# The sample tile of a decoder trunk: its low parts in the unused half of its stationary operand, two products a block instead of three

## The chip, the cores and the metric

The kernel runs on one core of one Trainium2 chip. The metric is the device time of one execution in microseconds: the median of the runs of one program. The profiled execution is one further run with its own time.

## The reference, cut to what matters

One inference step of a two-layer decoder trunk: layer 0 mixes with chunkwise retention plus memory attention, layer 1 with forgetting attention over a shared, paged K/V cache plus memory attention. Each layer ends in a gated feed-forward network with a causal convolution. There are 1024 prompt rows (one sequence) and 64 sample rows (8 sequences of 8 new tokens), model width 1024.

```python
def retention_mixer(a, w_in, w_out, mk, mv, S0, pos):
    z = a @ w_in
    ...
    return jnp.concatenate([r, m], axis=-1) @ w_out, S

def conv_ffn(a, w_up, cw, cb, w_down, buf):
    u = a @ w_up
    ...
    y = (jax.nn.gelu(gate, approximate=True) * val) @ w_down

def trunk(...):
    for layer in range(DEPTH):
        a = rmsnorm(h, p['g_mix_pre'][layer])
        ...
        h = h + rmsnorm(o, p['g_mix_post'][layer])
        f, buf = conv_ffn(rmsnorm(h, p['g_ffn_pre'][layer]), ...)
        h = h + rmsnorm(f, p['g_ffn_post'][layer])
```

The matrix products are the bulk of the work. Prompt and sample rows go through the same weights.

## The kernel before, in words

**Rows and parts.** The 1088 rows lie in nine tiles of 128 rows: tiles 0 to 7 are prompt rows, tile 8 (`PT`) holds the 64 sample rows and 64 rows of zeros. Every fp32 operand x is split into a high part (rounded by ACT to fp32r) and a low part (x minus high, made by DVE). A product a·w is three matmuls for each block k of 128 inner rows: a_lo·w_hi, a_hi·w_hi, a_hi·w_lo, all added in one PSUM bank. Where activations are stationary (project, mix_out, ffn_down), the matmul has 128 rows of one tile as its stationary operand and 512 weight columns as the moving one. So the sample tile costs as much as a prompt tile, though half of its stationary columns are zeros.

**Stages.** They run one after another, each a block with an instruction stream for each engine, kept in step by semaphores, with a barrier between stages: project (memory, then w_in_a: five chunks of 512 columns), attend_a, mix_out, ffn_up, ffn_down, project (w_kv: three chunks), queries, attend_b, and once more mix_out, ffn_up and ffn_down.

**project (L397).** For each chunk n: ACT splits the eight weight blocks (`split`, L456; from raw weights loaded by SP), DVE makes the low parts (L506, L510), PE runs over the nine tiles with 24 matmuls each (L541 to L543), ACT evacuates each bank (`evac`, L466, L468) and POOL stores it (L562). Tile t uses bank t, tile 8 uses bank 4. ACT's order is: split of chunk n, evacuation of tile 8 of chunk n - 1, evacuations of tiles 0 to 7. A weight block is overwritten once the last tile of the chunk has used it (`w_used`). In the first chunk the class `Rows` also normalises and transposes the rows (`hi` L293, `lo` L338).

**mix_out (L584).** For each of nine tiles in the order of `tiles`: transpose (`turn_c`, L774), split by ACT and DVE (L664, L720), 48 matmuls into two of four banks (`multiply`, L786 to L788), norm, residual, second norm (`stat_o` L668, `norm_o` L727 to L734, `stat_h` L675, `norm_h` L738 to L741), transpose back (`turn_n`, L796) and split (L685, L748). PE's order is multiply(i), turn_c(i + 2), turn_n(i - 1); turn_n waits for the norms of its tile.

**ffn_up (L1505).** Weights are stationary and rows are the moving operand (1088 of them), so padding costs nothing on PE (L1636). For each of 44 steps (22 a layer) the result y is split (L1581, L1622) and stored by POOL in tiles (L1675).

**ffn_down (L1686).** Two halves n of 512 output columns, nine tiles each: 18 items, 22 blocks of three matmuls each (L1881 to L1883). y_hi and y_lo of a tile are loaded by SP into one of two slots (`load_y`, L1734), for item i after item i - 2 has ended. SP's queue runs in order; among the y loads stand those of weights (`load_w`, L1728) and of residual rows (`load_x`, L1741). ACT keeps the first half (`keep_half`, L1773, L1776) and splits the weights of the second half before it keeps the last tile (L1769); after each item of the second half come the norms (`norm_o`, `norm_h`, and `tile` on DVE), with stores of h (L1794) and, in layer 0, h_n (L1803).

**queries (L1891)** begins with the gate logits (L2010 to L2012): three spans of 384 rows as moving operand.

The order of the load that the text follows:

```python
for i in range(2, len(items)):
    if i == TILES - 1:
        load_w(1, range(WS))
    load_y(i)
    if i == TILES:
        load_w(1, range(WS, W))
    if TILES + 2 <= i:
        load_x(i - TILES)
```

Of the kernel before, what the change touches and what calls it, by code (L numbers as in the profile page):

```python
# [63 lines left out]
DEPTH = 2  # L64
PAGE = 128
# [134 lines left out]

class Rows:
# [88 lines left out]
    def hi(self, act, t):  # L290
        for j in range(2):
            act.wait_ge(self.turned, 2 * t + j + 1)
            self.g.nc.scalar.activation(  # L293
                self.a[0][:, 4 * j:4 * j + 4, t * P:t * P + P],
                self.g.ps[:, self.bank(t, j), :].rearrange("p (k r) -> p k r", k=4), ACT.Copy).then_inc(
                    self.rows_hi_done, 1)
# [38 lines left out]
    def lo(self, dve, t):  # L335
        for j in range(2):
            dve.wait_ge(self.rows_hi_done, 2 * t + j + 1)
            self.g.nc.vector.tensor_tensor(  # L338
                self.a[1][:, 4 * j:4 * j + 4, t * P:t * P + P],
                self.g.ps[:, self.bank(t, j), :].rearrange("p (k r) -> p k r", k=4),  # L340
                self.a[0][:, 4 * j:4 * j + 4, t * P:t * P + P].bitcast(F32), ALU.subtract).then_inc(
                    self.rows_lo_done, 1)
# [54 lines left out]
def project(g, a, w, n_chunks, tiles, outs, silu=(), rows=None, gain=None):  # L397
# [16 lines left out]
    wg = g.sb("wg", [P, KD]) if gain is not None else None  # L414
    stored = [g.pool_sem(f"stored{s}") for s in range(S)]
# [9 lines left out]
    with nc.Block(no_gpsimd_drain=True) as block:  # L425
# [20 lines left out]
        def _(act):  # L446
# [11 lines left out]
            def evac(n, t):  # L458
                if t < T1:
                    act.wait_ge(z_done, n * T1 + t + 1)  # L460
                else:
                    act.wait_ge(w_used, n * KD + KD)
                need(act, stored[t % S], (n * US + t // S) * 16 * stores)
                cut = silu[n] if isinstance(n, int) and n < len(silu) else 0
                if cut:
                    nc.scalar.activation(z[:, t % S, :cut], g.ps[:, bank(t), :cut], ACT.Silu).then_inc(z_out, 1)  # L466
                if cut < NC:
                    nc.scalar.activation(z[:, t % S, cut:], g.ps[:, bank(t), cut:], ACT.Copy).then_inc(z_out, 1)  # L468
# [32 lines left out]
        def _(dve):  # L501
            def body(n):
# [16 lines left out]
            repeat(dve, n_chunks, body)  # L519

        @block.tensor
        def _(pe):
            def body(n):
                for t in range(tiles):
# [11 lines left out]
                    for k in range(KD):  # L536
# [4 lines left out]
                        nc.tensor.matmul(o, al, w_hi[:, k], start=(k == 0), stop=False)  # L541
                        nc.tensor.matmul(o, ah, w_hi[:, k], start=False, stop=False)  # L542
# [41 lines left out]
def mix_out(g, a, w_raw, loaded, w, w_next, cat, x, post_gain, pre_gain, h_out, tiles):  # L584
# [25 lines left out]
    a_hi, a_lo = a  # L610


    def product(i):
        return g.ps[:, 2 + 2 * (i % 2):4 + 2 * (i % 2), :].rearrange("p n c -> p (n c)")
# [7 lines left out]
    with nc.Block(no_gpsimd_drain=True) as block:  # L622
# [30 lines left out]
        def _(act):  # L653
# [6 lines left out]
            def hi_c(i):  # L660
                need(act, o_in, i - 1)
                for j in range(2):
# [2567 lines left out]
```

## Time and profile before

| | |
|---|---|
| median of 3 runs | 3417.69 us |
| lowest, highest | 3416.21, 3427.99 us |
| the profiled execution's own time | 3426.69 us |
| its span, first to last instruction | 3424.9 us |
| mean granted clock of TensorE | 0.951 |
| busy share of the span: PE, PEld, DVE, ACT, POOL | 91%, 76%, 38%, 29%, 10% |
| matmuls on PE | 19505 |

PE is TensorE's matmuls, PEld its loads of stationary operands, DVE the vector engine, ACT the scalar engine, POOL GpSimd; a q behind an engine's name marks its queue of DMA issues. A granted clock of 1.00 is 2.4 GHz, 0.5 is 1.2 GHz. "L541" is line 541 of the kernel. In a row of the timeline the first number is the start in the span, the second the length; brackets give the idle time before it and what ended it.

### The profile page before, as it was taken

The page shows a single profiled execution, that of the slowest core. Times are in us where ns is not written, and L with a number is a line of the kernel's source. Part 1 is how long each engine was busy: PE and PEld are TensorE (multiplying, and loading weights), DVE is VectorE, ACT ScalarE, POOL GpSimd, SP SyncE. Part 2 cuts the span into 40 slices and gives each one's busy share as a digit, 9 for nine tenths or more (in the row PEclk, how much of TensorE's full clock was granted, in tenths as well). Part 3 has the DMA queues.
Part 4 walks back from the last instruction along what each step waited for, and adds up shares of the span by engine and source line. Part 5 has one row for each costly group of instructions (what it writes and reads, how often), then busy time and mean ns, then how long its engine had stood idle before and what let it go on. Part 6 is the DMA issues. An engine that isn't in the chain of part 4 may idle for free. (4 is left out here: it accounts for less than half of the span.)

```text
span 3424.9 us, 52175 instructions
## 1 busy us (share of the span) xinstructions
PE 3128.2 (91%) x19505; PEld 2604.6 (76%) x19505; DVE 1317.0 (38%) x2470; ACT 995.9 (29%) x2141; POOL 337.6 (10%) x719
## 2 busy tenths in 40 slices
PE   6998879899999799979898998897698999996999
PEld 5886668899999678868793444443488999996887
DVE  3202655455555402220323444443244555553022
ACT  4312453222222302121123443442332222232020
POOL 0010220011111100001000111112101111110000
PEclk9998769999999899989998999998899999998999
DMA  5223443222322457831219998999732232325575
GB/s 200 89 81 111 153 170 112 104 95 87 104 78 92 150 218 293 281 148 73 86 46 353 343 360 322 347 352 335 264 135 89 78 104 78 104 72 215 205 276 203
DMA packets 206648, 599.99 MB, mean 175 GB/s; under 512 B 40753, under 2 KB 71858, under 8 KB 188290
## 3 DMA queue, kind: packets, MB, share of 16 engines
q1 hardware_dynamic: 169194, 489.76, 39.4%
q0 software_dynamic: 29280, 83.40, 7.6%
q10 hardware_dynamic: 7992, 24.41, 1.8%
q8 instruction: 113, 1.85, 0.2%
q14 instruction: 69, 0.57, 0.0%
HBM read 487.88 MB, written 109.59 MB: 174 GB/s over the span
## 5 line engine op out<-in xcount | busy, mean ns | idle before, releaser
L1636 PE MATMUL ps<-a_lo,ffn_up_w_hi 128*128 128x364 f32 (+1 forms) x2112 | 467.8, 330 | 8.7 <-DVE ffn_up_w_lo L1593 8.7
L1636 PE MATMUL ps<-a_hi,ffn_up_w_hi 128*128 128x364 f32 (+1 forms) x2112 | 467.1, 330 | 0.0
L1636 PE MATMUL ps<-a_hi,ffn_up_w_lo 128*128 128x364 f32 (+1 forms) x2112 | 467.1, 330 | 0.0
L1636 PEld LDWEIGHTS ps<-a_lo,ffn_up_w_hi 128*128 128x128 f32 x2112 | 367.8, 189 | 9.5 <-DVE ffn_up_w_lo L1593 9.5
L1636 PEld LDWEIGHTS ps<-a_hi,ffn_up_w_hi 128*128 128x128 f32 x2112 | 367.5, 188 | 0.0
L1636 PEld LDWEIGHTS ps<-a_hi,ffn_up_w_lo 128*128 128x128 f32 x2112 | 367.4, 188 | 0.0
L1881 PE MATMUL ps<-ffn_down_w_hi,ffn_down_y_lo 128*128 128x512 f32 x792 | 313.2, 395 | 54.0 <-DMA ffn_down_y_lo<-y_lo 29.2
L1882 PE MATMUL ps<-ffn_down_w_hi,ffn_down_y_hi 128*128 128x512 f32 x792 | 311.3, 393 | 0.0
L1883 PE MATMUL ps<-ffn_down_w_lo,ffn_down_y_hi 128*128 128x512 f32 x792 | 311.0, 393 | 0.0
L1573 ACT ACTIVATE ffn_up_up<-ps 128x364 f32<-128x364 f32 (+1 forms) x264 | 101.2, 457 | 587.0 <-PE ps L1636 587.0
L541 PE MATMUL ps<-project_w_hi,a_lo 128*128 128x512 f32 x608 | 240.4, 395 | 21.3 <-DVE project_w_lo L510 19.4
L1611 DVE TENSOR_SCALAR ffn_up_cp<-ffn_up_up,ffn_up_tp 128x1024 f32<-128x1024 f32 x88 | 71.5, 813 | 462.6 <-ACT ffn_up_us L1575 460.7
L542 PE MATMUL ps<-project_w_hi,a_hi 128*128 128x512 f32 x608 | 238.4, 392 | 0.0
L543 PE MATMUL ps<-project_w_lo,a_hi 128*128 128x512 f32 x608 | 238.2, 392 | 0.0
L1615 DVE SCALAR_TENSOR_TENSOR ffn_up_cp<-ffn_up_up,ffn_up_tp,ffn_up_cp 128x1024 f32<-128x1024 f32 x176 | 225.7, 1282 | 0.0
L1881 PEld LDWEIGHTS ps<-ffn_down_w_hi,ffn_down_y_lo 128*128 128x128 f32 x792 | 150.7, 190 | 90.1 <-DMA ffn_down_y_lo<-y_lo 52.5
L1883 PEld LDWEIGHTS ps<-ffn_down_w_lo,ffn_down_y_hi 128*128 128x128 f32 x792 | 150.5, 190 | 31.7
L1882 PEld LDWEIGHTS ps<-ffn_down_w_hi,ffn_down_y_hi 128*128 128x128 f32 x792 | 150.9, 191 | 30.7
L1828 DVE TENSOR_TENSOR ffn_down_w_lo<-w_raw,ffn_down_w_hi 128x512 fp32r<-128x512 f32 x88 | 55.4, 687 | 260.2 <-ACT ffn_down_w_hi L1769 260.2
L541 PEld LDWEIGHTS ps<-project_w_hi,a_lo 128*128 128x128 f32 x608 | 115.4, 190 | 45.4 <-DVE project_w_lo L510 19.4
L543 PEld LDWEIGHTS ps<-project_w_lo,a_hi 128*128 128x128 f32 x608 | 115.2, 190 | 24.2
L542 PEld LDWEIGHTS ps<-project_w_hi,a_hi 128*128 128x128 f32 x608 | 115.5, 190 | 23.4
(320 smaller groups left out, 4582.3 us busy)
## 6 DMA issues: line engine op xcount, KB each, us to landing
attend_b_kr<-in_cache_kt SPq DMA_DIRECT2D x256, 384.0 KB, 5.7
attend_b_vr<-in_cache_v SPq DMA_DIRECT2D x256, 384.0 KB, 6.3
ffn_down_y_hi<-y_hi SPq DMA_DIRECT2D x34, 1408.0 KB, 6.2
ffn_down_y_lo<-y_lo SPq DMA_DIRECT2D x34, 1408.0 KB, 10.4
w_raw<-in_w_up SPq DMA_DIRECT2D x44, 1024.0 KB, 7.6
y_hi<-ffn_up_y_hi POOLq DMA_DIRECT2D x44, 576.0 KB, 4.3
y_lo<-ffn_up_y_lo POOLq DMA_DIRECT2D x44, 576.0 KB, 8.4
w_raw<-in_w_down SPq DMA_DIRECT2D x44, 512.0 KB, 8.0
```

The lines of the kernel that those rows point to most:

```text
L541: nc.tensor.matmul(o, al, w_hi[:, k], start=(k == 0), stop=False)
L542: nc.tensor.matmul(o, ah, w_hi[:, k], start=False, stop=False)
L543: last = nc.tensor.matmul(o, ah, w_lo[:, k], start=False, stop=(k == KD - 1))
L1573: nc.scalar.activation(up[:, x, CW - 1 + c0:CW - 1 + c0 + cn], g.ps[:, 3 * x + j, 0:cn], ACT.Copy).then_inc(u_copied, 1)
L1611: nc.vector.tensor_scalar(out, src(0), tap(0), tap(3), ALU.mult, ALU.add).then_inc(tap0, 1)
L1615: nc.vector.scalar_tensor_tensor(out=out, in0=src(j), scalar=tap(j), in1=out, op0=ALU.mult, op1=ALU.add).then_inc(done, 1)
L1636: last = nc.tensor.matmul(g.ps[:, 3 * x + j, 0:cn], w, m[:, k, c0:c0 + cn], start=(k == 0 and n == 0), stop=(k == KD - 1 and n == 2))
L1828: V.tensor_tensor(w_lo[:, k], raw[:, i % WS, k % K2], w_hi[:, k].bitcast(F32), ALU.subtract).then_inc(w_lo_done, 1)
L1881: nc.tensor.matmul(o, yl, w_hi[:, k], start=(k == 0), stop=False)
L1882: nc.tensor.matmul(o, yh, w_hi[:, k], start=False, stop=False)
L1883: last = nc.tensor.matmul(o, yh, w_lo[:, k], start=False, stop=(k == KF - 1))
```

## The change

The 64 low parts of the sample tile are put into columns 64 to 127 of its a_hi, c_hi and y_hi. The product with w_hi then gives the high product in PSUM rows 0 to 63 and the low one in rows 64 to 127, and the product with w_lo adds the remaining term (and, in the lower rows, low times low). Two matmuls a block do it instead of three. Afterwards ACT copies rows 64 to 127 of the bank into SBUF, DVE adds them to rows 0 to 63, and the evacuation or norm reads the sum. In mix_out and ffn_down the tile order becomes 0 to 6, 8, 7. ffn_up stores y_lo for the eight prompt tiles only, and the low parts of the sample rows go into the free columns of y_hi. ffn_down loads y_hi alone for the sample tile, in two halves. The gate logits' third span shrinks from 384 to 320 columns, with a memset of the rest.

The diff, cut to its core:

```diff
+TILE_ORDER = (*range(PT - 1), PT, PT - 1)
...
 class Rows: def lo(self, dve, t):
+            outs = [self.a[1][:, 4 * j:4 * j + 4, t * P:t * P + R]]
+            if t == PT:
+                outs.append(self.a[0][:, 4 * j:4 * j + 4, TOK:ROWS])
+            for out in outs:
+                last = self.g.nc.vector.tensor_tensor(out, turned, hi, ALU.subtract)
+            last.then_inc(self.rows_lo_done, 1)
...
 project: def evac(n, t):
+                if fold and t == T1:
+                    nc.scalar.activation(z_low[NS:], g.ps[NS:, bank(t), :], ACT.Copy).then_inc(low_out, 1)
+                    act.wait_ge(sum_done, n + 1)
+                    R, src = NS, z_sum
...
+            def sum_parts(n):
+                dve.wait_ge(low_out, n + 1)
+                nc.vector.tensor_tensor(z_sum[0:NS], g.ps[0:NS, bank(T1), :], z_low[NS:], ALU.add).then_inc(sum_done, 1)
+            def step(n):
+                body(n)
+                if fold and not first(n):
+                    sum_parts(n - 1)
...
+            repeat(dve, n_chunks, step)
+            if fold:
+                sum_parts(n_chunks - 1)
...
+                        if fold and t == T1:
+                            nc.tensor.matmul(o, ah, w_hi[:, k], start=(k == 0), stop=False)
+                        else:
+                            nc.tensor.matmul(o, al, w_hi[:, k], start=(k == 0), stop=False)
+                            nc.tensor.matmul(o, ah, w_hi[:, k], start=False, stop=False)
                         last = nc.tensor.matmul(o, ah, w_lo[:, k], start=False, stop=(k == KD - 1))
...
 mix_out: def stat_o(i):
+                if i == SI:
+                    need(act, h_sum, i)
+                    nc.scalar.activation(low[NS:], banks(i)[NS:], ACT.Copy).then_inc(low_out, 1)
+                    act.wait_ge(sum_done, 1)
...
+            def sum_parts(i):
+                need(dve, n_turned, 2 * (i - 1))
+                dve.wait_ge(low_out, 1)
+                V.tensor_tensor(product(i), banks(i)[0:NS], low[NS:], ALU.add).then_inc(sum_done, 1)
...
+                        if i != SI:
+                            nc.tensor.matmul(o, c_lo[:, i % 2, k], w_hi[:, n, k], start=(k == 0), stop=False)
+                        nc.tensor.matmul(o, c_hi[:, i % 2, k], w_hi[:, n, k], start=(i == SI and k == 0), stop=False)
...
 ffn_up: DVE and POOL
-                    nc.vector.tensor_tensor(y_parts[1][:, u], y[:], y_parts[0][:, u].bitcast(F32),
+                    nc.vector.tensor_tensor(y_parts[0][:, u, TOK:], y[:, SEQ:], y_parts[0][:, u, SEQ:TOK].bitcast(F32),
+                                            ALU.subtract)
+                    nc.vector.tensor_tensor(y_parts[1][:, u], y[:, 0:SEQ], y_parts[0][:, u, 0:SEQ].bitcast(F32),
                                             ALU.subtract).then_inc(y_lo_done, 1)
...
 ffn_down: def load_y(i):
+                t = items[i][1]
+                if t == PT:
+                    for k0 in (0, KF // 2):
+                        ks = slice(k0, k0 + KF // 2)
+                        sp.dma_start(y_hi[:, i % 2, ks].bitcast(F32), y_in[0][t][:, ks]).then_inc(y_loaded[i % 2], 16)
+                    return
...
 def keep_half(t):
+                if t == SI:
+                    nc.scalar.activation(low[NS:], g.ps[NS:, t % 8], ACT.Copy).then_inc(low_out, 1)
+                    act.wait_ge(sum_done, 1)
+                    nc.scalar.activation(half[r, t], total[r], ACT.Copy).then_inc(half_out, 1)
...
 def norm_o(t):
+                if t == SI:
+                    nc.scalar.activation(low[NS:], g.ps[NS:, (TILES + t) % 8], ACT.Copy).then_inc(low_out, 1)
+                    act.wait_ge(sum_done, 2)
...
+            def sum_parts(n):
+                dve.wait_ge(low_out, n + 1)
+                need(dve, half_out, n * (SI + 1))
+                V.tensor_tensor(total[0:NS], g.ps[0:NS, (n * TILES + SI) % 8, :], low[NS:], ALU.add).then_inc(
+                    sum_done, 1)
...
+                    if t != PT:
+                        nc.tensor.matmul(o, yl, w_hi[:, k], start=(k == 0), stop=False)
+                    nc.tensor.matmul(o, yh, w_hi[:, k], start=(t == PT and k == 0), stop=False)
...
 queries: def gate_logits():
-                for s in range(3):
-                    o = g.ps[0:H_FOX, GZ + s, 0:W]
+                for s, (c0, cn) in enumerate(SPANS):
+                    o = g.ps[0:H_FOX, GZ + s, 0:cn]
...
-            mix_out(..., range(TILES))
+            mix_out(..., TILE_ORDER)
```

Here SI is the sample tile's place in the order (7), T1 the last place (8), NS = 64, TOK = 1088, ROWS = 1152.

## Rows read from the trace of the kernel before

**Rows 1.** The profile page, part 1: busy time, share and instructions.
```profile
PE 3128.2 (91%) x19505; PEld 2604.6 (76%) x19505; DVE 1317.0 (38%) x2470; ACT 995.9 (29%) x2141; POOL 337.6 (10%) x719
```

**Rows 2.** Busy time by stage: project, mix_out, ffn_down; PEclk is the granted clock.
```profile
core 0: us, PE busy (x) PEld busy (x) DVE busy (x) ACT busy (x) POOL busy (x), PEclk, DMA share, GB/s
111.00:312.00 201.00, 201.00 (x889) 166.50 (x888) 21.39 (x32) 43.62 (x78) 19.99 (x37) 1.00 0.21 80
515.00:617.00 102.00, 99.68 (x494) 83.05 (x493) 49.18 (x68) 36.59 (x76) 0.00 (x0) 1.00 0.35 129
1224.00:1464.00 240.00, 239.95 (x1059) 198.41 (x1057) 44.82 (x78) 43.87 (x96) 0.00 (x0) 1.00 0.69 255
```

**Rows 3.** Groups of instructions: xcount, busy us, mean ns, idle before them.
```profile
L541 PE MATMUL ps<-project_w_hi,a_lo 128*128 128x512 f32 x608 | 240.4, 395 | 21.3 <-DVE project_w_lo L510 19.4 <-DVE project_w_lo L506 2.0
...
L1881 PE MATMUL ps<-ffn_down_w_hi,ffn_down_y_lo 128*128 128x512 f32 x792 | 313.2, 395 | 54.0 <-DMA ffn_down_y_lo<-y_lo 29.2 <-DVE ffn_down_w_lo L1828 24.6
```

**Rows 4.** Timeline of PE in queries, gate logits: start, length, instruction.
```profile
1659.99 0.33 PE L2011 MATMUL ps<-a_hi,queries_wh 128*12 128x384 f32 x1
1660.16 0.34 PE L2012 MATMUL ps<-a_hi,queries_wl 128*12 128x384 f32 x1
```

**Rows 5.** project: last evacuation (timeline), and the group of weight splits on DVE.
```profile
1640.33 0.60 ACT L468 ACTIVATE project_z<-ps 128x512 f32<-128x512 f32 x1 [4.76 <-PE ps L543]
...
L510 DVE TENSOR_TENSOR project_w_lo<-project_raw,project_w_hi 128x512 fp32r<-128x512 f32 x56 | 36.6, 690 | 147.9 <-ACT project_w_hi L456 147.6
```

**Rows 6.** Timeline of mix_out, layer 0: start of block 7, chains of tiles 6 and 7.
```profile
595.02 0.49 PE L786 MATMUL ps<-mix_out_w_hi,mix_out_c_lo 128*128 128x512 f32 x1
...
599.61 1.28 DVE L741 SCALAR_TENSOR_TENSOR mix_out_y<-mix_out_x,mix_out_stat,mix_out_pre 128x1024 f32<-128x1024 f32 x1
...
606.25 1.03 ACT L668 ACTIVATE mix_out_square<-ps 128x1024 f32<-128x1024 f32 x1 [7.63 <-PE ps L788]
...
609.24 1.23 DVE L734 TENSOR_TENSOR mix_out_x<-mix_out_x,mix_out_y 128x1024 f32<-128x1024 f32 x1
...
612.21 1.29 DVE L741 SCALAR_TENSOR_TENSOR mix_out_y<-mix_out_x,mix_out_stat,mix_out_pre 128x1024 f32<-128x1024 f32 x1
```

**Rows 7.** ffn_down: block starts, issues of y_lo, KB and us to landing.
```profile
1299.23 0.39 PE L1881 MATMUL ps<-ffn_down_w_hi,ffn_down_y_lo 128*128 128x512 f32 x1
...
1299.79 0.43 SPq L1734 DMA_DIRECT2D ffn_down_y_lo<-y_lo  x1
...
ffn_down_y_lo<-y_lo SPq DMA_DIRECT2D x1, 1408.0 KB, 9.2
...
ffn_down_y_lo<-y_lo SPq DMA_DIRECT2D x1, 1408.0 KB, 13.9
...
1433.87 0.39 PE L1881 MATMUL ps<-ffn_down_w_hi,ffn_down_y_lo 128*128 128x512 f32 x1
...
1434.43 1.15 SPq L1734 DMA_DIRECT2D ffn_down_y_lo<-y_lo  x1
...
ffn_down_y_lo<-y_lo SPq DMA_DIRECT2D x1, 1408.0 KB, 13.1
...
3387.29 0.39 PE L1881 MATMUL ps<-ffn_down_w_hi,ffn_down_y_lo 128*128 128x512 f32 x1
...
3387.86 0.43 SPq L1734 DMA_DIRECT2D ffn_down_y_lo<-y_lo  x1
...
ffn_down_y_lo<-y_lo SPq DMA_DIRECT2D x1, 1408.0 KB, 10.3
```

**Rows 8.** ffn_down of layer 1: PE behind two waits, and the clock behind the longer.
```profile
3151.42 0.50 PE L1881 MATMUL ps<-ffn_down_w_hi,ffn_down_y_lo 128*128 128x512 f32 x1 [1.50 <-DVE ffn_down_w_lo L1828]
...
3151.98 0.39 PE L1883 MATMUL ps<-ffn_down_w_lo,ffn_down_y_hi 128*128 128x512 f32 x1
...
3161.30 0.79 PE L1881 MATMUL ps<-ffn_down_w_hi,ffn_down_y_lo 128*128 128x512 f32 x1 [3.73 <-DMA ffn_down_y_lo<-y_lo]
...
3177.85 0.39 PE L1881 MATMUL ps<-ffn_down_w_hi,ffn_down_y_lo 128*128 128x512 f32 x1
...
3161.00:3164.60 3.60, 3.30 (x8) 2.62 (x9) 0.00 (x0) 0.00 (x0) 0.00 (x0) 0.53 1.03 415
```

More of the change, by code:

```diff
@@ L414, in project @@
     wg = g.sb("wg", [P, KD]) if gain is not None else None
+    fold = tiles == TILES
+    z_low, z_sum = (g.sb(n, [P, NC]) if fold else None for n in ("z_low", "z_sum"))
+    low_out, sum_done = g.sem("low_out"), g.sem("sum_done")
     stored = [g.pool_sem(f"stored{s}") for s in range(S)]
@@ L610, in mix_out, with rows, banks @@
     a_hi, a_lo = a
+    SI = tiles.index(PT)
+    low_out, sum_done = g.sem("low_out"), g.sem("sum_done")
+    low = square
+    def rows(i):
+        return slice(0, tile_rows(tiles[i]))
+    def banks(i):
+        return g.ps[:, 2 + 2 * (i % 2):4 + 2 * (i % 2), :].rearrange("p n c -> p (n c)")
     def product(i):
-        return g.ps[:, 2 + 2 * (i % 2):4 + 2 * (i % 2), :].rearrange("p n c -> p (n c)")
+        return ys[0:NS, i % 2] if i == SI else banks(i)
     def turned(bank):
@@ L1516, in ffn_up @@
     cp = g.sb("cp", [P, 2, TOK])
-    y = g.sb("y", [P, ROWS])
-    y_parts = [g.sb(f"y_{n}", [P, U, ROWS], F32R) for n in ("hi", "lo")]
+    y = g.sb("y", [P, TOK])
+    y_parts = [g.sb("y_hi", [P, U, ROWS], F32R), g.sb("y_lo", [P, U, SEQ], F32R)]
     tp = g.sb("tp", [P, 2 * KF, 4])
@@ L1580, in body @@
                     need(act, y_stored[u], 32 * i)
[L1581 removed]
+                    nc.scalar.activation(y_parts[0][:, u, 0:TOK], y[:], ACT.Copy).then_inc(y_hi_done, 1)
             split(0, 0, 0)
@@ L1711, in ffn_down, with rows, product @@
     T1 = TILES - 1
-    items = [(n, t) for n in range(2) for t in range(TILES)]
+    items = [(n, t) for n in range(2) for t in TILE_ORDER]
+    SI = TILE_ORDER.index(PT)
+    low, total = g.sb("low", [P, NC]), g.sb("total", [P, NC])
+    low_out, sum_done = g.sem("low_out"), g.sem("sum_done")
     def used(i):
-        n, t = items[i]
-        return (z_done, n * T1 + t + 1) if t < T1 else (w_used, (n + 1) * KF)
-    def product(t):
-        return g.ps[:, (TILES + t) % 8, :]
+        n, j = divmod(i, TILES)
+        return (z_done, n * T1 + j + 1) if j < T1 else (w_used, (n + 1) * KF)
+    def rows(j):
+        return slice(0, tile_rows(TILE_ORDER[j]))
+    def product(j):
+        return total[0:NS] if j == SI else g.ps[:, (TILES + j) % 8, :]
     with nc.Block(no_gpsimd_drain=True) as block:
@@ L1780, in norm_o @@
                 act.wait_ge(*used(TILES + t))
+                r = rows(t)
                 need(act, o_sum, t)
@@ L2110, in logits_out @@
             def logits_out():
-                for s in range(3):
+                for s, (c0, cn) in enumerate(SPANS):
                     act.wait_ge(zt_in, s + 1)
-                    nc.scalar.activation(zt[:, s * W:s * W + W], g.ps[0:H_FOX, GZ + s, 0:W], ACT.Copy).then_inc(
+                    nc.scalar.activation(zt[:, c0:c0 + cn], g.ps[0:H_FOX, GZ + s, 0:cn], ACT.Copy).then_inc(
                         zt_done, 1)
@@ L3014, in build @@
     cat, h_n = scratch("cat", [ROWS, D]), scratch("h_n", [ROWS, D])
-    y_parts = [scratch(f"y_{n}", [TILES, P, KF, P]) for n in ("hi", "lo")]
+    y_parts = [scratch("y_hi", [TILES, P, KF, P]), scratch("y_lo", [PT, P, KF, P])]
     with ExitStack() as ctx:
```

118 lines of the change are left out of this document (63 added, 55 removed).

## The prediction

> **What bounds the kernel now.** I read the profile page first, then the busy times by stage, then the groups of instructions, then single instructions at the places that the change touches. The page says that PE is busy for 91% of the span [rows 1]. That is a mean over stages, so the next view is the one by stage. In the three kinds of stage that the change touches PE has next to no idle time: all of 201 us in project, 99.7 of 102 us in mix_out, 239.95 of 240 us in ffn_down, each at a granted clock of 1.00, the 2.4 GHz level [rows 2]. There a matmul taken away is time taken away, as long as what comes after it is ready in time.
>
> What is one matmul worth? Its group says 395 ns [rows 3], and that is the trap: this is the length of a pipelined instruction. The step from one start to the next is what counts, and the stage view gives it: 240 us hold 1059 matmuls, 0.2266 us each, and 201 us hold 889, 0.226 us [rows 2]. I use 0.2266.
>
> A sentence apart on the Trainium skill: TensorE: Matmul & The Clock Gate, Back-to-back issue gap, gives about 131 ns a matmul for a sustained stream of 512 columns; this trace does not agree, its step is 0.2266 us [rows 2]. With that figure the 184 matmuls counted below would be an estimated 24.1 us, and the outcome would lie where rival 3 puts it.
>
> **Removed matmuls.** The sample tile loses one product in three.
> - project: eight passes with nine tiles (five chunks of w_in_a, three of w_kv), eight blocks each: 64. The count fits: 608 = 2 x 2 x 8 + 8 x 9 x 8 [rows 3].
> - mix_out: two layers, two halves, eight blocks: 32.
> - ffn_down: two layers, two halves, 22 blocks: 88, of 792 = 2 x 2 x 9 x 22 [rows 3].
>
> 184 x 0.2266 = 41.7 us. The gate logits of queries lose 64 of 384 columns in 24 matmuls. A step there is 0.17 us for 384 columns [rows 4], so 24 x 0.17 x 64/384 = 0.7 us. Sum of the gains: 42.4 us.
>
> **Added work in project.** The lower half of the bank is copied by ACT, DVE adds, ACT evacuates the sum. Within a stage this has cover: the bank is needed again only at t = 4 of the next chunk, four blocks of 24 x 0.2266 = 5.4 us later. ACT is held until DVE has split eight blocks of the next chunk (690 ns each [rows 5], 5.5 us in all), and its next evacuation is due 5.4 us after the chunk's start; if it came a microsecond late, PE would not notice, since seven other banks lie ahead. The split of the next chunk also follows the sample tile, whose blocks now step by 2 x 0.2266 = 0.45 us instead of 0.68. DVE makes one part in 0.69 us and PE uses one in 0.68 us, and the first is ready before the sample tile ends, so nothing waits; without that cover it would be some 2 us a chunk. At the end of a stage nothing covers the chain: one more ACT copy of 512 columns, 0.60 us, one more DVE operation, 0.69 us [rows 5], and a handover. I take 1.35 us for each of two stages, 2.7 us; the bounds are 1 and 2 us each.
>
> **Added work in mix_out.** The sample tile moves to place 7 and a prompt tile ends the stage, so the last chain is as long as before: it costs nothing, as long as the two chains that the shortened block must cover have room. The chain of tile 6 ends at 599.61 + 1.28 = 600.9 us, and block 7 starts at 595.02 us and will now take 32 x 0.2266 = 7.25 us, to 602.3 us: 1.4 us to spare [rows 6]. The sample tile's own chain was 7.3 us (606.25 to 612.21 + 1.29 us [rows 6]). It gains a copy of 1024 columns (1.03 us, the ACT row of that width) and a sum (1.23 us, the DVE row), 9.6 us in all, against 10.9 us of matmuls for the last tile. If either margin were missed it would be 1 to 2 us a layer.
>
> **ffn_up and the stores.** One short DVE instruction is added against 128 padded columns fewer in ACT and DVE, beside a PE that never waits for them; y_lo stores eight tiles instead of nine. I count zero, with 0.3 us either way at the end of each of the two stages.
>
> **ffn_down: the moved step that is not free.** A y slot is loaded when the block two before has ended, so the next block's load must land within the sample tile's matmuls. These shrink from 14.96 us to 44 x 0.2266 = 9.97 us. The waits fall on item 8 (first half) and item 17 (second half), the block behind the sample tile. The sample tile's own load is half as large; it isn't late.
> - Item 8, layer 0: y_lo is issued at 1299.79 us and takes 9.2 us, so it lands at 1309.0 us. The block before starts at 1299.23 us and would end at 1309.2 us [rows 7]. Just in time: 0, with up to 1 us if it varies. The weights queued ahead of it were issued a block earlier. I take layer 1 to be the same.
> - Item 17, layer 0: issued at 1434.43 us, 13.1 us under way, 1447.5 us; the block before starts at 1433.87 us and would end at 1443.8 us [rows 7]. Wait: 3.7 us. Here x, h and h_n share the DMA engines, and the longest such load took 13.9 us.
> - Item 17, layer 1: 3387.86 + 10.3 = 3398.2 us against 3387.29 + 9.97 = 3397.3 us [rows 7]: 0.9 us.
>
> Queues: SP waits in order, and load_x of the sample tile stands ahead of load_y(17); it waits for a store two tiles back and is through before the block ends, as now. load_w for the second half lies behind load_y(9) as before. On ACT the longer keep_half delays the weight split of the second half by about 1.4 us, but its later blocks wait for raw weights behind that same y load anyway.
>
> A stall has a second price. In layer 1 PE waited 3.73 us for y_lo; the matmuls behind it ran at a granted clock of 0.53 in that stretch, about the 1.2 GHz level, and the block took 3177.85 - 3161.30 = 16.55 us instead of 14.96: 1.6 us more. After a wait of 1.50 us the starts stood 0.28 us apart on average over the next two steps, so nearly no price [rows 8]. The same page of the Trainium skill, TensorE: Matmul & The Clock Gate, HAM oscillation — how this bites in real kernels, says that blocks shorter than the wait for their next operand send the clock down time after time; these rows agree for the longer wait and not for the shorter. So I charge 3.7 + 1.6 us in layer 0 and 0.9 us in layer 1, 6.2 us, with bounds of 0 and, at all four places, 4 x 5.3 = 21.2 us.
>
> **Sum.** 42.4 - 2.7 - 6.2 = 33.5 us. The profiled execution took 3426.69 us (span 3424.9 us), so it should become 3393.2 us. The runs' median is 9.0 us below the profiled one; I take the same difference off it: 3417.69 - 33.5 = 3384.2 us, 1.0% faster. About 0.5%, 17 us, can be told from no change here.
>
> **Rivals.**
> 1. The loads arrive in time after all, as the sample tile's half-size load leaves the engines freer: 42.4 - 2.7 = 39.7 us, 3378 us. Against it: the competing stores of h and h_n are unchanged. 0.18.
> 2. The rule on the clock holds at each of the four ffn_down handovers, also where my margin is 0.2 us: 42.4 - 2.7 - 21.2 = 18.5 us, 3399 us. For it: that thin margin; against it: the 1.50 us wait. 0.10, of which 0.04 within 0.5%.
> 3. The change doesn't do what it says: the removed product isn't what PE's step consists of, or ACT and DVE hold PE at the handovers, and less than 17 us remain: about 3405 us. Against it: PE without a gap in 201 and 240 us [rows 2]. 0.04.
> 4. Slower: the same stall, 3.7 us and 1.6 us of half clock, behind every shortened sample block: eight in project, two in mix_out, four in ffn_down. 14 x 5.3 = 74 us against 39.7 us gained gives +34.5 us, 3452 us. It decides from the eighth stall on (39.7 / 5.3 = 7.5). Against it: outside ffn_down no load is awaited at these places. 0.02.
>
> The forecast holds 0.66. Faster: 0.66 + 0.18 + 0.06 = 0.90; within 0.5%: 0.04 + 0.04 = 0.08; slower: 0.02. The range goes from rival 1 less 3 us for the measurement, 3375 us, to 3397 us, which takes in waits at three of the four places (42.4 - 2.7 - 15.9 = 23.8 us, 3394 us) and a little more, and leaves out rivals 2 to 4, 0.16.
>
> **What the changed profile should show.** PE's matmuls: 64, 32 and 88 fewer with a_lo, c_lo and y_lo, and the step still 0.2266 us. Sample blocks of 3.6, 7.25 and 10 us. No idle PE before the first block of a project chunk. In ffn_down two waits of PE for y_lo at item 17, some 3.7 and 0.9 us, the first with a clock below 1; none above 1 us at item 8. Each project stage's last store some 1.35 us later after its last matmul. I would be wrong if PE waited at project's handovers or in mix_out, if the step grew, or if the waits at item 8 were as long as those at item 17.

## The result, and the profile after

The changed kernel took 3397.86 us (median of 4 runs, 3392.93 to 3400.93) against 3422.84 us of the kernel before: a ratio of 0.9925, interval 0.9906 to 0.9945. It is 25 us faster, less than the 33.5 us of the forecast, and 0.9 us beyond the upper end of its range. The same kernel, measured twice more beside the experiments, came to 3389.79 us (ratio 0.9908, interval 0.9891 to 0.9926) and 3389.10 us (0.9893, 0.9873 to 0.9913), some 33 us under the kernel before. Two things are to be explained: why one program gives 25 and 33 us, and whether its stages moved as forecast.

Part 1 of the page of the changed kernel, beside [rows 1]:

```profile
PE 3095.7 (91%) x19321; PEld 2572.3 (76%) x19321; DVE 1324.8 (39%) x2531; ACT 998.7 (29%) x2155; POOL 334.1 (10%) x719
```

19505 - 19321 = 184 matmuls are gone, as counted. The busy times by stage, beside [rows 2] (project, mix_out of layer 0, ffn_down of layer 0; the columns are those of [rows 2]):

```profile
104.00:304.00 200.00, 199.71 (x886) 165.16 (x884) 23.77 (x40) 44.80 (x86) 20.55 (x38) 1.00 0.21 82
508.50:611.00 102.50, 98.12 (x481) 81.95 (x480) 49.92 (x69) 37.60 (x77) 0.00 (x0) 0.98 0.34 129
1218.00:1448.00 230.00, 228.91 (x1009) 188.94 (x1008) 46.22 (x80) 44.51 (x97) 0.00 (x0) 1.00 0.69 254
```

The step is still 200 / 886 = 0.226 us. project has 0.3 us of idle PE, ffn_down 1.1 us, and mix_out 4.4 us where it had 2.3: the middle row is the one to follow up. Stage by stage, each from its first instruction to that of the next (worked out from the timelines; before: two profiles, changed: three; kv and queries are taken together, since an early DVE memset shifts the mark between them; the last row ends with the stage's last instruction):

| stage | before, us | changed, us | mean difference | forecast |
|---|---|---|---|---|
| project, w_in_a | 298.4, 298.3 | 291.0, 290.8, 291.4 | -7.3 | -7.7 |
| attend_a | 178.4, 179.0 | 179.5, 175.7, 179.9 | -0.3 | 0 |
| mix_out, layer 0 | 134.3, 133.7 | 134.3, 133.9, 134.1 | +0.1 | -3.6 |
| ffn_down, layer 0 | 304.3, 304.1 | 296.2, 296.5, 294.2 | -8.6 | -4.7 |
| project w_kv and queries | 310.1, 308.6 | 306.3, 306.3, 306.9 | -2.9 | -4.8 |
| attend_b | 647.5, 650.0 | 653.4, 645.6, 651.3 | +1.3 | 0 |
| mix_out, layer 1 | 141.6, 140.9 | 137.8, 137.9, 138.3 | -3.3 | -3.6 |
| ffn_down, layer 1 | 287.6, 287.6 | 278.5, 279.1, 277.8 | -9.1 | -9.1 |

The six stages that the change touches gain 31.1 us, against a forecast of 33.5. The two attention stages, whose code it leaves alone, differ between executions of one program: 832.9 us together in the first profile of the changed kernel, 821.3 in the second, 11.6 us of the 11.7 by which those two executions differ. In the first profile of each kernel they are 7.0 us longer after the change than before it. So the first question is answered by the table for the profiled executions; for the runs without a profile it is likely but not shown. The second is not: mix_out of layer 0 gives nothing in any profile, though it has 16 matmuls fewer, and ffn_down of layer 0 gives almost twice what was forecast.

ffn_down of the changed kernel first, single instructions: the blocks behind the sample tile (item 8 and item 17 of layer 0, item 17 of layer 1), and the issue and landing of y_lo for item 17, beside [rows 7]:

```profile
1302.84 0.50 PE L1977 MATMUL ps<-ffn_down_w_hi,ffn_down_y_lo 128*128 128x512 f32 x1 [0.39 <-DMA ffn_down_y_lo<-y_lo]
...
1423.24 0.43 SPq L1809 DMA_DIRECT2D ffn_down_y_lo<-y_lo  x1
...
ffn_down_y_lo<-y_lo SPq DMA_DIRECT2D x1, 1408.0 KB, 10.2
...
1433.51 0.50 PE L1977 MATMUL ps<-ffn_down_w_hi,ffn_down_y_lo 128*128 128x512 f32 x1 [0.70 <-DMA ffn_down_y_lo<-y_lo]
...
3376.07 0.50 PE L1977 MATMUL ps<-ffn_down_w_hi,ffn_down_y_lo 128*128 128x512 f32 x1 [0.71 <-DMA ffn_down_y_lo<-y_lo]
```

The waits stand where they were forecast, but none is over 0.71 us, and item 8 of layer 1 begins without one: with the slower matmuls behind them they cost 2.7 us in all, not 6.2. The load took 10.2 us instead of the 13.1 us of [rows 7].

### The profile page after: what moved, and what is told of

Its sections match the earlier page's. It is cut to its first block and busy times, and to the rows that moved or that the text cites. A ratio compares the mean times of both kernels' runs of the same rounds, so it can differ in the third digit from the quotient of the medians.

```text
span 3399.2 us, 51900 instructions
## 1 busy us (share of the span) xinstructions
PE 3095.7 (91%) x19321; PEld 2572.3 (76%) x19321; DVE 1324.8 (39%) x2531; ACT 998.7 (29%) x2155; POOL 334.1 (10%) x719
## 3 DMA queue, kind: packets, MB, share of 16 engines
q8 instruction: 112, 1.84, 0.2%
## 5 line engine op out<-in xcount | busy, mean ns | idle before, releaser
L1977 PE MATMUL ps<-ffn_down_w_hi,ffn_down_y_lo 128*128 128x512 f32 x704 | 279.1, 397 | 54.6 <-DMA ffn_down_y_lo<-y_lo 51.1
L574 PE MATMUL ps<-project_w_hi,a_lo 128*128 128x512 f32 x544 | 215.7, 397 | 21.5 <-DVE project_w_lo L529 19.3
L575 PE MATMUL ps<-project_w_hi,a_hi 128*128 128x512 f32 x544 | 214.0, 393 | 0.0
L1977 PEld LDWEIGHTS ps<-ffn_down_w_hi,ffn_down_y_lo 128*128 128x128 f32 x704 | 134.2, 191 | 87.9 <-DMA ffn_down_y_lo<-y_lo 54.4
L574 PEld LDWEIGHTS ps<-project_w_hi,a_lo 128*128 128x128 f32 x544 | 103.7, 191 | 43.0 <-DVE project_w_lo L529 19.3
L2911 ACT ACTIVATE attend_b_p<-ps,attend_b_neg_max 128x256 f32<-128x256 f32 (+7 forms) x130 | 87.0, 670 | 151.2 <-DVE attend_b_neg_max L3002 117.6
L2801 PE MATMUL ps<-attend_b_kr,attend_b_qc 128*32 128x512 f32 x1024 | 129.2, 626 | 0.0
## 6 DMA issues: line engine op xcount, KB each, us to landing
ffn_down_y_lo<-y_lo SPq DMA_DIRECT2D x30, 1408.0 KB, 10.2
```

Of the source, the lines that this page charges most:

```text
L1977: nc.tensor.matmul(o, yl, w_hi[:, k], start=(k == 0), stop=False)
L2801: last = nc.tensor.matmul(g.ps[rows_of(q), bank, :], qc[:, b, i], kr[:, slot * GP:slot * GP + GP, c], start=False, stop=(i >= G))
L2911: nc.scalar.activation(p[:, s, 0:w], scores_of(s)[:, 0:w], ACT.Exp, bias=neg_max[:, s:s + 1], accum_out=sums[:, n % 2, s:s + 1]).then_inc( ...
```

## The experiments

Twelve kernels ran, four in each of three groups; a group shares a chip and its runs of the kernel before.

### Is the product worth what was reckoned, and is the loss only execution?

**again** is the changed kernel as it is, **base** the kernel before as it is.

> The changed kernel once more, for a second profile and a narrower ratio. Theory 1: the 8 us that are missing from the forecast of 33.5 us lie in waits for DMA that vary from execution to execution (attend_b 648.5 us against 642.6, a place that the change doesn't touch; and waits for c behind the x load in mix_out of layer 0, 3.6 us). Then this profile has attend_b at another length, by 3 us or more, or the mix_out of layer 0 a few us shorter than 133.8 us, and the ratio over more runs lies between 0.990 and 0.993. Rival: the change itself causes both; then attend_b is again 648.5 us within 1 us, mix_out of layer 0 133.8 us within 1 us, and the ratio 0.9925 or above.

> The kernel before once more, timed against itself: ratio 1.000 within 0.002. Theory 1: attend_b and the mix_out of layer 0 are not the 642.6 us and 133.9 us of the first profile again, but differ by some us. Rival: both are the same within 1 us, so that the 5.9 us more in the changed kernel are the change's.

Measured: again 3389.79 us, base 3423.84 us (ratio 1.0005, interval 0.9994 to 1.0017). The attention stages do carry the difference between the two profiled executions of the changed kernel, as the table shows (the expectations count attend_b from a later mark, 642.6 and 648.5 us for the 647.5 and 653.4 of the table). But mix_out of layer 0 stayed at 133.9 us, and 133.7 us in base: there the theory that a single execution was to blame falls.

**third_back** gives the sample tile a third matmul a block again, in all three kinds of stage, so that its output counts one product twice (the edit in project):

```diff
                         nc.tensor.matmul(o, ah, w_hi[:, k], start=(k == 0), stop=False)
+                        nc.tensor.matmul(o, ah, w_hi[:, k], start=False, stop=False)
                     last = nc.tensor.matmul(o, ah, w_lo[:, k], start=False, stop=(k == KD - 1))
```

> The changed kernel with a third matmul a block of the sample tile: the product of the high operand with w_hi is made twice, in project, mix_out and ffn_down, so that its output counts that part twice. Everything else stays. Theory: each of the 184 matmuls is worth one step of 0.2267 us, 41.7 us, less the waits for y behind the short blocks that vanish (1.8 us in the profile): 39 to 41 us above the changed kernel, that is 13 to 16 us above the kernel before, which is then what the change costs beside the matmuls. Rival: the products were partly hidden, and the kernel comes back to the time before, 25 us above the changed one.

Measured: 3427.76 us, 38.0 us over again, a microsecond less than expected; the ratio to the kernel before is 1.0017 (1.0005 to 1.003). 184 x 0.2266 = 41.7 us was the term, so the product is sized well. Most of the 4 us that are missing stand in the table further down: with the third product mix_out of layer 0 takes 134.1 us, as long as without it.

**full_load** loads two whole parts for the sample tile in ffn_down, as the kernel before does, the second in vain:

```diff
-                    for k0 in (0, KF // 2):
-                        ks = slice(k0, k0 + KF // 2)
-                        sp.dma_start(y_hi[:, i % 2, ks].bitcast(F32), y_in[0][t][:, ks]).then_inc(y_loaded[i % 2], 16)
+                    for src, dst in ((y_in[0][t], y_hi), (y_in[1][0], y_lo)):
+                        sp.dma_start(dst[:, i % 2].bitcast(F32), src).then_inc(y_loaded[i % 2], 16)
```

> The changed kernel, but for the sample tile ffn_down loads y_hi and, in vain, a y_lo of another tile, 2.8 MB as for the other tiles, not 1.4 MB. Theory: item 17's y_lo was in time (10.2 us under way, where before it took 13.1) because the half-size load before it let the store of h land earlier, so that the x load went ahead 4.5 us before y_lo's issue and not 1.6 us; with the full load the x load is again just ahead of it, y_lo takes 12 to 14 us, and PE waits 3 to 4 us before item 17 in layer 0, with 1 to 2 us at half clock behind it: 4 to 6 us slower. Rival: the size of that load is not the reason, y_lo lands as in the changed kernel, PE waits 0.7 us within 0.5, and the time is the same within 0.2%.

Measured: 3389.86 us, the same as again, and waits of 0.28 us (item 8) and 1.18 us (item 17) in layer 0, 0.47 us in layer 1. So the halved load is not what made item 17's load fast: the rival is right. What then? The repeated profile of the kernel before (base) has the same load, with nothing changed, at

```profile
ffn_down_y_lo<-y_lo SPq DMA_DIRECT2D x1, 1408.0 KB, 11.3
```

and in the eleven other profiles in which it has its place in the queue it took 10.1 to 11.3 us. The 13.1 us of [rows 7] were one execution's: there the load of x went out 1.58 us ahead of y_lo, in base 3.71 us (1429.80 to 1433.51 us), in the changed kernel 4.9 to 7.1 us. In the first profile of the changed kernel three other loads of y_lo, issued 1.5 to 2.0 us behind an x load (1363.40, 1378.36 and 1393.32 us), took 13.2 to 13.3 us. That the x load so close ahead made it slow fits these numbers, but was not tried.

### What holds mix_out of layer 0?

Two views of the kernel before, ahead of block 2. The timeline (h is the store of tile 0, x the load of tile 2, c the load of tile 3):

```profile
520.71 0.35 ACTq L679 DMA_DIRECT2D h<-mix_out_x  x1
...
523.42 0.33 SPq L634 DMA_DIRECT2D mix_out_x<-in_x  x1
...
523.79 0.43 SPq L631 DMA_DIRECT2D mix_out_c<-cat  x1
...
528.03 1.09 PE L774 MATMUL ps<-ident,mix_out_c 128*128 128x128 f32 x8 [1.02 <-DMA mix_out_c<-cat]
...
529.75 0.47 PE L786 MATMUL ps<-mix_out_w_hi,mix_out_c_lo 128*128 128x512 f32 x1
```

The same places in the changed kernel, and behind them those ahead of block 4:

```profile
514.24 0.35 ACTq L728 DMA_DIRECT2D h<-mix_out_x  x1
...
517.68 0.33 SPq L676 DMA_DIRECT2D mix_out_x<-in_x  x1
...
518.06 0.43 SPq L673 DMA_DIRECT2D mix_out_c<-cat  x1
...
522.50 1.58 PE L834 MATMUL ps<-ident,mix_out_c 128*128 128x128 f32 x8 [1.96 <-DMA mix_out_c<-cat]
...
525.44 0.77 PE L847 MATMUL ps<-mix_out_w_hi,mix_out_c_lo 128*128 128x512 f32 x1
...
542.52 0.33 ACTq L728 DMA_DIRECT2D h<-mix_out_x  x1
...
546.85 0.33 SPq L676 DMA_DIRECT2D mix_out_x<-in_x  x1
...
551.73 1.09 PE L834 MATMUL ps<-ident,mix_out_c 128*128 128x128 f32 x8 [2.05 <-DMA mix_out_c<-cat]
...
553.46 0.47 PE L847 MATMUL ps<-mix_out_w_hi,mix_out_c_lo 128*128 128x512 f32 x1
```

The chain is the same in both. SyncE issues x(i), which waits until the store of tile i - 2 has landed; c(i + 1) stands behind it in the queue; PE turns c(i + 1) before it begins block i. So PE waits for c, and c for a store. In the changed kernel the store of tile 0 takes 3.44 us (514.24 to 517.68) where it took 2.71, that of tile 2 takes 4.33 us where it took 2.67. Both blocks lie ahead of the sample tile.

What makes a store of 512 KB longer? The view of DMA queues of the kernel before, windows 515.0 to 515.5 us and 541.0 to 541.5 us (queue, kind: packets, MB, share of 16 engines):

```profile
q8 instruction: 1, 0.02, 14.6%
...
q8 instruction: 1, 0.02, 12.3%
```

The changed kernel, windows 514.0 to 514.5 us and 543.5 to 544.0 us, with the landing of the second store:

```profile
q8 instruction: 1, 0.02, 14.3%
...
q10 hardware_dynamic: 52, 0.21, 103.3%
q8 instruction: 1, 0.02, 11.8%
...
h<-mix_out_x ACTq DMA_DIRECT2D x1, 512.0 KB, 4.3
```

Queue q8, of the kind "instruction", brings code: 112 packets in the changed kernel, 1.84 MB, so 16.4 KB each. In ffn_down of the kernel before they come at 1233, 1262, 1291, 1320 and 1349 us, every 29 us or 128 matmuls, each with the load of its stationary operand, so 256 instructions of PE. One holds a DMA engine for about 0.143 x 16 x 0.5 = 1.1 us. Before, they came at 515.0 and 541.0 us, 5 us ahead of a store; now they come on the stores. The Trainium skill, Runtime: NRT & Kernel Launch, Instruction fetch mechanics, says that an engine's sequencer fetches its next 256 instructions, 16 KiB, over a DMA queue of its own while it executes, and calls the cost mostly hidden: the size and the pace agree with these rows, the hiding is what the next runs put to the test.

Theory A: with 40 matmuls fewer in the code of the first project, PE's code loads fall elsewhere in mix_out. Theory B: something in the changed stage itself. Four runs tell them apart.

**pad32**: 32 transposes of 32 x 32, whose result nothing reads, at the head of PE's stream in mix_out of layer 0 (PAD is 32 there and 0 in layer 1).

```diff
+            for _ in range(PAD.pop(0)):
+                nc.tensor.transpose(g.ps[0:32, 0, 0:32], g.ident[0:32, 0:32], g.ident[0:32, 0:32])
             turn_c(0)
```

> 32 tiny transposes (32x32, of the identity) are put ahead of the first tile of the first output projection, where TensorE idles some 9 us for its first load anyway; they compute nothing that is used. What they change is the place in TensorE's instruction stream at which its next code load comes. Theory A (the first output projection gains nothing because a code load of TensorE, one 16 KB packet of the instruction queue every 26 us or so, now falls on the stores of tiles 0 and 2: at 510.5 and 539.5 us in the changed kernel, where those stores run from 510.8 and 539.1, against 515.0 and 541.0 in the kernel before, where they run from 520.7 and 546.4): the code loads come some 7 us earlier in the stage, off the stores; from store to next x load 2.7 us again instead of 3.4 and 3.6 to 4.3; gaps ahead of blocks 2 and 4 3.2 and 2.5 us instead of 5.3 and 3.5 to 4.2; stage 130.3 us instead of 133.9; whole time 3 to 4 us under the changed kernel. Theory B (something of the changed stage itself, such as the other tile order or the longer path of the sample tile, keeps its loads back): gaps 5.3 and 3.5 to 4.2 stay, stage 133.9, time within 1 us of the changed kernel.

**proj_undone**: `project` and `Rows` of the kernel before in the changed kernel. **proj_only**: the reverse, `mix_out`, `ffn_up`, `ffn_down` and the y buffers of the kernel before, with the changed projections and gate logits.

> The projections as before (three products for every tile, operand written by the old code), all else as changed. Both theories: first projection 298.3 us instead of 290.9 (+7.4), second pair of projection stages together +3 to +4. Theory A (code loads on the stores): TensorE's stream has its 40 matmuls ahead of the first output projection again, the code loads fall at the place of before, gaps ahead of blocks 2 and 4 3.2 and 2.5, first output projection 130.4 us; whole time 3390 + 11 - 3.5 = 3397 to 3398. Theory B (the stage itself): first output projection 133.9 as in the changed kernel, whole time 3401.

> Only the projections as changed; the output projections and the feed-forward stages are the code of before, tile order of before too. Both theories: first projection 291, second pair -3 to -4. Theory A: the code loads fall on the stores of tiles 0 and 2 although this stage is the one of before: gaps ahead of blocks 2 and 4 5.3 and 3.5 to 4.2 instead of 3.1 and 2.5, first output projection 137 to 137.6 us instead of 133.7 to 134.3; whole time 3423 - 11 + 3.3 = 3415. Theory B: gaps 3.1 and 2.5, first output projection 134, whole time 3412.

**c_first**: the load of c ahead of the x load that waits (`load` was c(i), then x(i)).

```diff
-            for i in range(2, T):
-                load(i)
+            load_c(2)
+            for i in range(2, T):
+                if i + 1 < T:
+                    load_c(i + 1)
+                load_x(i)
```

> The changed kernel, with one order of SyncE's queue in the output projections turned round: the load of the next tile of cat is issued ahead of the load of x that waits for the store of h, not behind it. Theory A: no wait for cat is left ahead of blocks 2, 4, 6 and 7, wherever the code loads fall, and every gap there comes to about 1.9 us, that of the odd blocks; first output projection 134 - 6 = 128, second 138 - 4.5 = 133.5; whole time 9 to 11 us under the changed kernel, about 3380. Rival C (cat is not what ends last; behind it stands the chain of the tile before, over the norms and its transposes): gaps ahead of blocks 2 and 4 stay at 3 us or more, whole time at most 5 us lower.

Measured in mix_out of layer 0, from the timelines and the queue view (code load: start of its 0.5 us window behind the start of block 0; store to x: issue of h to issue of x, tiles 0 and 2; gap: start of the last matmul of a block to start of the first of the next; us; the code load that follows comes 25 to 29 us later, about the distance between the two stores):

| kernel | code load | store to x | gap ahead of blocks 2, 4 | stage |
|---|---|---|---|---|
| before | 12.2 | 2.71, 2.67 | 3.12, 2.55 | 134.3 |
| third_back | 12.5 | 2.67, 2.64 | 3.22, 2.42 | 134.1 |
| proj_undone | 11.7 | 2.70, 2.67 | 3.43, 2.62 | 130.8 |
| pad32 | 12.8 | 2.68, 2.64 | 3.36, 2.50 | 130.2 |
| changed, first profile | 17.7 | 3.44, 4.33 | 5.28, 4.16 | 134.3 |
| again | 17.7 | 3.42, 3.63 | 5.38, 3.45 | 133.9 |
| full_load | 17.6 | 3.31, 3.83 | 5.23, 3.68 | 133.9 |
| proj_only | 17.4 | 3.31, 3.34 | 3.83, 2.98 | 134.8 |
| c_first | 18.5 | 3.18, 3.55 | 1.89, 1.90 | 128.3 |

The store of tile 0 is issued 17.9 us behind the start of block 0 in the kernel before (520.71 - 502.83) and in the changed one (514.24 - 496.35). Where the code load comes 11.7 to 12.8 us behind that start, the stores take 2.6 to 2.7 us; where it comes 17.4 to 18.5 us behind it, they take 3.2 to 4.3 us, whatever code the stage has. Theory A is shown: 32 idle transposes give the stage its 3.7 us back, undoing project alone gives it back too, and doing project alone lengthens the stores in a mix_out that was not touched. So the cost of a code load is not hidden here when it falls on such a store. In proj_only PE's wait grew less than A had said, the stage by 0.5 to 1.1 us and not by 3: PE's clock did not fall there (granted 1.00 from 513.2 to 517.2 us).

The whole times: pad32 3388.63 us (ratio 0.9913, 0.9895 to 0.9932), no better than the changed kernel, where A had said 3 to 4 us less. This is not against A. The padding moved the code loads of layer 1 as well, and put one at 2484.0 us on a store there. The timeline of pad32, block 2's store in layer 0, and a store of layer 1:

```profile
504.36 0.35 ACTq L729 DMA_DIRECT2D h<-mix_out_x  x1
...
507.04 0.33 SPq L677 DMA_DIRECT2D mix_out_x<-in_x  x1
...
511.91 1.09 PE L835 MATMUL ps<-ident,mix_out_c 128*128 128x128 f32 x8 [1.25 <-DMA mix_out_c<-cat]
...
2483.22 0.33 ACTq L729 DMA_DIRECT2D h<-mix_out_x  x1
...
2488.23 0.32 SPq L677 DMA_DIRECT2D mix_out_x<-h  x1
...
2492.85 1.09 PE L835 MATMUL ps<-ident,mix_out_c 128*128 128x128 f32 x8 [2.21 <-DMA mix_out_c<-cat]
```

5.01 us from store to x in the last three: mix_out of layer 1 took 140.7 us instead of 137.9. Layer 0 won 3.7 us, layer 1 lost 2.8 us. proj_undone came to 3399.31 us (0.9939, 0.9922 to 0.9956), where A had said 3397 to 3398 and B 3401: the time alone would not have told them apart. proj_only came to 3416.14 us (0.9988, 0.9971 to 1.0006), A 3415, B 3412.

c_first came to 3384.18 us (0.9892, 0.9875 to 0.9909), not 3380. Its timeline shows what the order does: c(2) and c(3) go out from 494.57 us on, and at block 2 PE turns c without a wait, though the store is still long:

```profile
494.57 2.17 SPq L673 DMA_DIRECT2D mix_out_c<-cat  x2
...
514.90 0.35 ACTq L734 DMA_DIRECT2D h<-mix_out_x  x1
...
518.08 0.33 SPq L678 DMA_DIRECT2D mix_out_x<-in_x  x1
...
521.05 1.03 PE L840 MATMUL ps<-ident,mix_out_c 128*128 128x128 f32 x8
```

Every gap there is 1.9 us in both layers, but for the two of 1.02 us ahead of the second and the last block; the stages took 128.3 and 132.7 us, 5.6 and 5.2 us less than in again. Its attend_b took 653.5 us, which hides part of that in the whole time.

### The same order in the kernel before, and a faster version of both

**before_c** is the kernel before with the same turned order, **again2** the changed kernel, **c_again** the kernel of c_first. **c_and_y** adds this: the low parts of the tile behind the sample tile go, one block earlier, into the low-part buffer that the sample tile leaves free.

```diff
+                    if t == PT:
+                        sp.dma_start(y_lo[:, lo_slot(i + 1)].bitcast(F32), y_in[1][items[i + 1][1]]).then_inc(y_early, 16)
...
+                if i in after_sample:
+                    pe.wait_ge(y_early, 16 * (after_sample.index(i) + 1))
```

> The kernel before, with SyncE's loads of cat in the output projections issued ahead of the load of x that waits for a store. Theory A (in both kernels TensorE waits there for cat, which stands behind a store in SyncE's queue; the code loads only make that store longer): gaps ahead of all blocks but the second and the last 1.9 us; first output projection 134.0 - 1.2 - 0.65 - 0.6 - 0.65 = about 131 us, second 141.3 - 4.2 - 1 = about 136; whole time 8 us under the kernel before, about 3414. Rival D (the wait belongs to the changed kernel only): both stages as they were, 3422.

> The changed kernel, unchanged, beside the two below on the same chip. Theory A: first output projection 134 us with gaps of 5.3 and 3.5 to 4.2 ahead of blocks 2 and 4; projections, both feed-forward down stages and the second output projection within 0.6 us of the earlier profiles; the two attention stages anywhere between 170 and 180 and between 645 and 654, and the whole time 3388 to 3398 with them.

> The kernel with the loads of cat first, once more. Theory A: 128.3 and 132.7 us in the output projections, so 9 to 11 us under the changed kernel of the same chip, whatever the attention stages do to both. If only some 5 us come out, as between the earlier medians (3389.8 and 3388.6 against 3384.2), part of the gain is given back behind it.

> As the one before; and in the feed-forward down stages the low parts of the tile that follows the sample tile are loaded one block earlier, into the low-part buffer that the sample tile leaves free. Theory A: the waits left at those handovers (0.3 to 0.4 and 0.7 to 1.2 us in layer 0, 0.4 to 0.7 in layer 1, and 0.14 us of slower matmuls behind each) go: down stages 294.7 and 278 us instead of 296.5 and 278.9; whole time 2 to 3 us under the kernel with the loads of cat first. Rival E (the earlier load takes its bandwidth from the next tile's high parts, which then come late): waits of the same size at the same places or one block later, no gain.

Measured: before_c 3412.53 us (ratio 0.9975, 0.9960 to 0.9989), its mix_out stages 131.3 and 136.4 us: the wait for c is in the kernel before too, and without the change this order gains 7.5 us by these two stages, 9.4 us by the medians. again2 3389.10 us; c_again 3379.69 us (0.9876, 0.9855 to 0.9898), 9.4 us under it on the same chip, with 127.5 and 133.1 us. c_and_y 3375.99 us (0.9867, 0.9844 to 0.9889), the fastest, and its down stages took 293.9 and 277.1 us. The item behind the sample tile, layer 0, in its timeline:

```profile
1395.96 0.43 SPq L1820 DMA_DIRECT2D ffn_down_y_lo<-y_lo  x1
...
1419.62 0.39 PE L1995 MATMUL ps<-ffn_down_w_lo,ffn_down_y_hi 128*128 128x512 f32 x1
...
1419.85 0.39 PE L1993 MATMUL ps<-ffn_down_w_hi,ffn_down_y_lo 128*128 128x512 f32 x1
```

The handover is one step of 0.23 us; all four are. Rival E falls. The intervals of c_again and c_and_y overlap, so the 3.7 us between their medians show nothing by themselves. The handovers do: in c_again the starts stood 0.70 and 2.20 us apart at items 8 and 17 of layer 0 and 1.33 us at item 17 of layer 1. The down stages as a whole gained 2.0 us (294.6 and 278.4 us in c_again), since the first two items of layer 0 took 1.9 us longer.

## Why the prediction was wrong, point by point

- **Removed matmuls, 41.7 us: right.** 184 are gone, the step is unchanged, and putting one product back cost 38 us, 41.7 less what mix_out of layer 0 gave back.
- **project, 7.7 us: right** (7.3 us), no wait at the handovers. The second project with queries gave 2.9 us instead of 4.8. Split at the first matmul of queries, project w_kv gained 4.4 us (165.2 and 165.3 us before, 160.4 to 161.1 changed) where 4.1 was forecast; queries got 1.6 us longer (144.5 and 143.0, then 144.9, 144.9 and 146.1 us) instead of 0.7 us shorter. What differs there is the granted clock, behind an idle time of 1.7 us (1.3 us; the last section has the rows) and in the first 10 us of the stage (1.0 us; granted 0.81 and 0.82 before, 0.70 to 0.74 changed). The sum with w_kv varied by 3.1 us among the profiles with changed projections (303.8 in pad32 to 306.9 in again2).
- **mix_out: the step that failed.** "It costs nothing, as long as the two chains that the shortened block must cover have room": the chains had room, and layer 1 gave 3.3 of 3.6 us. But the step looked only at the sample tile and behind it. The loss is at blocks 2 and 4 of layer 0, ahead of it, and comes from an edit in another stage: 40 matmuls fewer in project moved PE's code loads onto two stores. 2.16 + 1.61 us of longer gaps and 0.44 us of slower matmuls at block 2 are 4.2 us, against 3.63 us removed. PE waiting in mix_out is one of the signs by which the prediction said it would be wrong. The page of the kernel before lists the instruction queue, and the prediction has no term for it.
- **ffn_down's waits, 6.2 us: mis-sized,** 2.7 us. Place and cause were right. The 13.1 us for item 17 were a single landing of a single execution; in the repeated profile of the same kernel it was 11.3 us, and 10.1 to 11.3 us in all others. Rival 1's reason, the halved load, was wrong too, by full_load.
- The two errors almost cancel: 31.1 us against 33.5. What took the result out of the range was **the level.** It rested on three runs of the kernel before (3417.69 us), whose later medians were 3421.6 to 3423.8 us, and no part of the range was there for attention stages that differ by 12 us between executions of one program. From 3422.84 us the same range would have reached to 3402 us; that the repeated measurements, 3389 to 3390 us, lie at 3422.84 - 33.5 = 3389.3 us is in part luck, as the two errors cancel.
- Rivals 2 to 4 did not come about: no half clock behind the waits of ffn_down (granted 1.00 for 4 us behind both in layer 0), no stall in project.

## What to carry to other kernels

Removing instructions moves the code loads of what comes behind them (here 40 matmuls in project moved that of mix_out by 5.5 us); where a stage's gain is missing at a place that the edit did not touch, look at the instruction queue beside the stores and loads there. A wait in an in-order queue should not stand ahead of a load that does not need it: turning the two round took these waits out of both kernels, with the code loads off the stores (before_c) and on them (c_first). Take a landing from more than one execution before it becomes a term of a sum.

## What the runs showed of the hardware that was not expected

One code load of 16.4 KB on one of 16 DMA engines lengthened a 512 KB store from 2.7 to as much as 4.3 us, and to 5.0 us once, more than the 1.1 us that it holds its engine. How much depends on when the code load ends. The two longest, the store of tile 2 in the changed kernel (0.1 us window from 543.7 us) and that in layer 1 of pad32 (from 2484.1 us):

```profile
q8 instruction: 1, 0.02, 59.1%
...
q8 instruction: 1, 0.02, 117.9%
```

These two code loads take 0.591 x 16 x 0.1 = 0.95 us and 1.89 us. In the traces they begin at 543.76 and 2484.18 us, so they end at 544.71 and 2486.07 us, and x goes out at 546.85 and 2488.23 us, 2.14 and 2.16 us later. In the 14 profiles 196 loads of x wait for a store (tiles 0 to 6, both layers). For 26 of them a code load was under way between the store's issue and theirs, and all 26 went out 2.1 to 2.3 us behind the code load's end. The other 170 went out 2.6 to 2.7 us behind the store's issue, but for the store of tile 5, which takes 2.9 to 3.1 us in layer 0 of every profile and in layer 1 of two, without a code load; the reason for that is open. So a code load that ends 0.5 us behind the store's issue costs nothing, and one that ends 2.8 us behind it costs 2.4 us. What ties the store's landing to that end was not tried.

The clock behind a wait of 2 us went both ways in one stage. Two windows of the changed kernel, from the first transposes behind the waits of 1.96 us (block 2) and 2.05 us (block 4); the number behind POOL's is the granted clock:

```profile
522.50:526.50 4.00, 4.00 (x19) 3.83 (x20) 3.97 (x5) 2.47 (x5) 0.00 (x0) 0.57 0.00 0
551.70:555.70 4.00, 3.97 (x26) 3.59 (x27) 3.96 (x6) 3.18 (x7) 0.00 (x0) 1.00 0.00 0
```

0.57 is near the 1.2 GHz level. It cost 1.2 us in the transposes (gap less wait: 5.28 - 2.34 us here, 3.12 - 1.40 us in the kernel before) and 0.44 us in the block; 1.00 cost nothing. Ahead of both waits PE had run two blocks with a gap of 1.0 and 1.9 us between them. The wait's length alone does not tell which it will be.

The queries stage shows the same with one idle time. In all 14 profiles PE stands idle for 1.71 or 1.72 us some 45 us into it, after 30 us at a granted clock of 1.00. In the 8 us behind that the granted clock was 1.00 in four profiles (base among them), 0.79 in seven (the first profiles of both kernels among them) and 0.57 in three (again2 among them). In the order base, changed, again2, with 52, 42 and 32 matmuls:

```profile
1693.25:1701.25 8.00, 7.97 (x52) 7.84 (x53) 5.08 (x15) 1.55 (x2) 0.00 (x0) 1.00 0.13 37
1675.30:1683.30 8.00, 7.98 (x42) 7.95 (x42) 4.01 (x13) 1.55 (x2) 0.00 (x0) 0.79 0.12 34
1673.25:1681.25 8.00, 7.97 (x32) 8.00 (x33) 4.02 (x13) 1.06 (x1) 0.00 (x0) 0.57 0.11 33
```

The same 50 matmuls there take 9.8, 11.3 and 12.9 us.

Why attend_a (165 to 180 us) and attend_b (644 to 654 us) differ so between executions stays open. In attend_a the granted clock differs too: it was 0.83 over the 165 us of before_c, 0.77 over the 170 us of pad32 and 0.69 over the 180 us of the changed kernel's first profile. Which of the two brings the other is not shown.
